# A gated-DeltaNet inference step on eight cores: the decay of the samples' states in four operations instead of one

**Profile.** One profiled execution on the slowest core, in us unless ns is written; L12 is line 12 of the kernel. 1 busy time (PEld: TensorE's weight loads), 2 busy tenths in 40 slices (PEclk: granted clock), 3 DMA queues, 4 the chain that ended last, 5 costly groups with the idle time before them and its releaser, 6 DMA issues. The chain is left out here.

```text
span 1576.5 us, 29312 instructions; the slowest of 8 cores (1557.0 to 1576.5 us)
## 1 busy us (share of the span) xinstructions
PE 1195.9 (76%) x9032; PEld 645.9 (41%) x9032; DVE 813.7 (52%) x1483; ACT 794.8 (50%) x1650; POOL 445.2 (28%) x722
## 2 busy tenths in 40 slices
PE   1322235888888887788798888888887379999997
PEld 1112222444444444445454445545454235444443
DVE  0133352657775675676755747757746211333335
ACT  1044422678767665566756667666545111343343
POOL 1000002333342332352454344524525111111110
PEclk9955557999898898989998889989979589999999
DMA  7622107021021030013032123020306981113113
GB/s 144 114 86 67 55 2 119 8 42 25 15 46 25 15 66 5 21 41 78 17 67 56 58 43 89 7 67 18 85 25 118 184 200 55 42 54 133 54 54 134
DMA packets 59941, 99.81 MB, mean 63 GB/s; under 512 B 13816, under 2 KB 39960, under 8 KB 56208
## 3 DMA queue, kind: packets, MB, share of 16 engines
q0 software_dynamic: 10352, 33.97, 13.6%
q1 hardware_dynamic: 49440, 63.98, 13.1%
HBM read 105.24 MB, written 27.11 MB: 84 GB/s over the span
## 5 line engine op out<-in xcount | busy, mean ns | idle before, releaser
L1244 PE MATMUL ps_B<-sb_hT,sb_wt 128*128 128x512 bf16 x1024 | 278.8, 403 | 24.5 <-DMA sb_wt<-w_head 14.9
L1306 PE MATMUL ps_B<-sb_hT,sb_arena 128*128 128x512 bf16 x1024 | 281.7, 404 | 17.7 <-ACT sb_arena L1470 5.9
L1581 DVE SCALAR_TENSOR_TENSOR sb_arena<-sb_arena,sb_vecs 128x1024 f32<-128x1024 f32 x144 | 202.2, 1405 | 59.3 <-POOL sb_arena L1061 56.3
L1533 ACT ACTIVATE sb_arena<-ps_B 128x256 bf16<-128x256 f32 x224 | 87.6, 394 | 136.5 <-PE ps_B L1353 135.9
L1788 PE MATMUL ps_B<-sb_hT,sb_arena 128*128 128x512 bf16 (+1 forms) x640 | 127.9, 343 | 26.8 <-PEq L962 24.9
L1244 PEld LDWEIGHTS ps_B<-sb_hT,sb_wt 128*128 128x128 bf16 x1024 | 93.3, 102 | 122.5 <-issue 53.9
L1306 PEld LDWEIGHTS ps_B<-sb_hT,sb_arena 128*128 128x128 bf16 x1024 | 93.2, 102 | 112.8 <-issue 45.8
L1840 DVE TENSOR_TENSOR sb_arena<-ps_B,sb_arena 128x512 f32<-128x512 f32 (+1 forms) x66 | 44.8, 678 | 156.4 <-PE ps_B L1788 156.4
L1639 DVE CAST_PREDICATED sb_arena<-sb_mkb,ps_B 128x256 bf16<-128x256 uint16 x160 | 69.1, 432 | 75.3 <-PE ps_B L1363 74.9
L1818 ACT ACTIVATE sb_arena<-ps_B 128x512 bf16<-128x512 f32 (+1 forms) x66 | 38.8, 587 | 128.4 <-PE ps_B L1788 128.3
L681 PE MATMUL ps_B<-sb_ident,sb_arena 128*128 128x128 f32 x128 | 31.1, 424 | 92.6 <-DVE sb_arena L656 92.6
(11 more groups left out here) (287 smaller groups left out, 2509.9 us busy)
## 6 DMA issues: line engine op xcount, KB each, us to landing
sb_arena<-xp SPq DMA_DIRECT2D x32, 512.0 KB, 4.0
sb_wt<-w_head POOLq DMA_DIRECT2D x8, 1024.0 KB, 8.8
sb_arena<-w_bra POOLq DMA_DIRECT2D x32, 256.0 KB, 4.6
S_s<-sb_arena SPq DMA_DIRECT2D x8, 1024.0 KB, 5.1
y_p<-sb_arena SPq DMA_DIRECT2D x16, 512.0 KB, 2.9
sb_wt<-ada_w POOLq DMA_DIRECT2D x6, 1024.0 KB, 12.6
za_scratch<-sb_arena SPq DMA_DIRECT2D x32, 128.0 KB, 2.3
xbs_scratch<-sb_arena SPq DMA_DIRECT2D x32, 128.0 KB, 1.9
```

The source lines that it names most:

```text
L1244: ins = pe.matmul(out=B[0][:, :], lhsT=wt[:, k, j * 128:(j + 1) * 128], rhs=hT[:, k, t0:t0 + 512], start=(k == 0), stop=(k == 7))
L1306: ins = pe.matmul(out=B[1][:, :], lhsT=wA[:, j, k, :], rhs=hT[:, k, t0:t0 + 512], start=(k == 0), stop=(k == 7))
L1533: A.up(act.activation(out=even(z["P"], l), in_=half(X[:, 0:256], l), func=AF.Copy, scale=-1.0), n, name)
L1581: d_c[j].up(dve.scalar_tensor_tensor(out=acc, in0=pres[j][:, t:t + HW], scalar=vecs[:, V_CB + t * 24 + ch:V_CB + t * 24 + ch + 1], in1=acc ...
```

**Old kernel.**

- time, median of 3 runs: 1629.19 us (1574.65, 1629.19, 1669.86)
- profiled execution, its own time: 1578.21 us
- its span on the slowest core: 1576.5 us (cores 1557.0 to 1576.5)
- TensorE matmul busy: 1195.9 us, 76% of the span
- VectorE busy: 813.7 us, 52%
- ScalarE busy: 794.8 us, 50%
- GpSimd busy: 445.2 us, 28%
- granted TensorE clock, mean, slowest core: 0.867

**Reference program.**

```python
# per sample and head: q, k, v (128,), beta, g scalars, S (128, 128)
S = S * exp(g)
S = S + k (outer) beta * (v - k^T S)
o = q^T S
...
new_delta_sample = S          # an output, (128 samples, 8 heads, 128, 128)
```

**Change tried.**

`eg` becomes four operations `eg0` to `eg3`, each over four states (128 x 512), listed in the plan as four steps of 0.95 us where there was one of 3.6 us. Addition `sa{i}` waits for `eg{i}`. The counter of GpSimd's sample steps has three more entries a head.

```diff
-            yield st("pool", k("eg"), 3.6, k("rw"), *([("A", 15, "m", 1)] if h == NH - 1 else []))
+            for i in range(4):
+                yield st("pool", k(f"eg{i}"), 0.95, k("rw"), *([("A", 15, "m", 1)] if h == NH - 1 else []))
...
-                yield st("dve", k(f"sa{i}"), 0.7, k(f"og{i}"), k("eg"))
+                yield st("dve", k(f"sa{i}"), 0.7, k(f"og{i}"), k(f"eg{i}"))
...
-        g_d = count("g_d", "qq kk qk aw w aq qg u kn t qc wm0 wm1 usp ksp km C0 C1 eg")
+        g_d = count("g_d", "qq kk qk aw w aq qg u kn t qc wm0 wm1 usp ksp km C0 C1 eg0 eg1 eg2 eg3")
...
-                                g_.wait_ge(g_d.sem, g_d.at(h - 1, "eg"))
+                                g_.wait_ge(g_d.sem, g_d.at(h - 1, "eg3"))
...
-                        elif name == "eg":
+                        elif name[:2] == "eg":
+                            x = int(name[2])
+                            four = slice(4 * x, 4 * x + 4)
                             g_.wait_ge(p_d.sem, p_d.at(h, "rw"))
-                            tt("eg", Ss, Ss, eg.unsqueeze(2).to_broadcast([128, NS, 128]))
-                            if h == NH - 1:
+                            tt(name, Ss[:, four, :], Ss[:, four, :], eg[:, four].unsqueeze(2).to_broadcast([128, 4, 128]))
+                            if h == NH - 1 and x == 3:
...
-                        dve.wait_ge(g_d.sem, g_d.at(h, "eg"))
+                        dve.wait_ge(g_d.sem, g_d.at(h, f"eg{g}"))
```

**Estimate beforehand.** The prediction took no engine alone to bound the kernel where the change acts. A gain of 4 to 6 us against 0 to 5 us more on GpSimd summed to some 3 us; it forecast 1618 us, range 1562 to 1657.

**Effect.** Change in run time: -1.3%.

The changed kernel takes 1553.7 us (median of 4 runs, lowest 1552.2); the kernel before, in the runs beside it, has its lowest time at 1573.94. The ratio is 0.9866, 95% interval 0.9837 to 0.9895: 1.34% or 21 us faster, clear of the noise, and less than 2%. (In some executions, of either kernel, the cores of one die show a lower granted clock and the time is some per cent longer; the ratios here leave these out, the medians 1629.19 and 1601.92 of before don't, and in later runs its median was 1573.1 to 1576.2.)

The account below looks back on a forecast made before the run.

Parts of the forecast that it names:

- No engine bounds the stage, GpSimd has slack: Fused stage: short waits between TensorE, ScalarE and VectorE; GpSimd waited 40.2 us for the scan's last product at one line.
- Four operations take 3.6 to 4.3 us a head: GpSimd's decay: four quarters replace one operation of 3645 ns, up to 0.65 us more a head, 5 us over eight heads.
- The gain is the earlier additions, 4 to 6 us at the end: Additions after the decay: 1 to 1.5 us earlier a head, 8 to 12 us in all, perhaps half reaching the end.
- The new order may move it by 10 or 15 us either way: Whole stage: the planner sees other steps and durations and orders it anew, 10 or 15 us faster or slower.
- Slower, 1660 us, if the new order makes the prompt's scan wait 4 us more a head: Convolution's GpSimd steps behind quarters, or sample products ahead of projections, delay the scan: 32 us over eight heads, about 1660 us.
- 1618 us, 1562 to 1657: Whole kernel: forecast time and range, the range set by the spread of three earlier times, 1574.65 to 1669.86 us.
- the sum of 3 us: Whole kernel: 4 to 6 us gained by earlier additions against 0 to 5 us more on GpSimd, some 3 us gained.

Follow-up runs that it names:

- the order planned with 3.9 us: Kernel before with only the planned duration of the decay step set to 3.9 us in place of 3.6, still one operation: ratio to before 1.0007.
- the order planned with 3.2 us: Kernel before with only the planned duration of the decay step set to 3.2 us in place of 3.6, still one operation: ratio to before 0.9971.

**Why the prediction was right about the direction and wrong about the cause and the size.**

**The main cause.** The kernel became 1.34% (21 us) faster because VectorE is no longer held up for up to 3.6 us at a time by GpSimd's decay operation, and because the planner, given other steps, ordered the whole stage anew. A hold is a VectorE instruction that takes longer because a GpSimd instruction runs beside it; the profile books it as busy time. In the same order, one copy in the prompt's scan took 3.12 us beside the one operation and 0.56 us beside the first of four. The order of before with four operations gave 0.36% (5.7 us); the new order with one operation gave 0.41% (6.5 us); the new order with four operations, even with all additions waiting for the last, gave 1.21% (19 us), more than the 0.77% of the two parts added. The likely reason: the new order puts a VectorE operation that can be held up under all eight decays (18.3 us of holds with the long operation; 13.5 in the old order, under five or six of them), and the quarters take that away (3.3 us). With the holds under all GpSimd operations counted, cutting the decay took off 5.7 us of them in the old order and 11.8 in the new one, and the kernel became 5.7 and 12.6 us faster. Read the other way, with quarters in both, the new order is worth 0.9964 to 0.9874, 0.9% or 14 us.

In the Trainium skill, "SBUF — State Buffer", section "Who interferes with whom", VectorE and GpSimd are said to share a pair of SBUF ports that one takes for its whole instruction while the other stands still; casts and copies in a two-port mode are said to need it, and so are operations with two SBUF inputs while GpSimd's instruction reads SBUF. The traces agree for the f32 to bf16 cast (3.62 us instead of 0.23, ending 0.09 us after the decay) and for the operation with two SBUF operands (3.69 instead of 1.28), and for the free passage of operations with one input in SBUF and the other in PSUM (0.35, 0.43 and 0.68 us, as always).

Point by point:

- *No engine bounds the stage, GpSimd has slack.* Right as busy shares go, and the step that failed hangs on it: the prediction took GpSimd's time as harmless wherever GpSimd itself waited later, and so put what the decay does to VectorE while it runs at nothing. GpSimd works 9.8 us longer after the change, 6.4 of them in the decay, and the kernel is faster: what mattered was not how long it works but how long one instruction of it is.
- *Four operations take 3.6 to 4.3 us a head.* Sized low: 4 x 1.137 = 4.5 us. Where nothing got in between they took 4.03 together, within the range; beside VectorE's longer operations four that stood together took 5.0 to 6.2. No cost of this shows in the time.
- *The gain is the earlier additions, 4 to 6 us at the end.* This is the term of the sum that failed. It rested on the last head, where the first addition began 1.5 us after the outer products were there, which was read as a wait for the decay. But VectorE had these two ahead of the addition (kernel before, core 7; start us, us, engine, line):

```profile
1222.09 0.35 DVE L1651 SCALAR_TENSOR_TENSOR sb_arena<-sb_arena,sb_egl,ps_B 128x128 f32<-128x128 f32 x1 [2.00 <-PE ps_B L1386]
1222.54 0.40 DVE L1658 CAST sb_arena<-sb_arena 128x128 bf16<-128x128 f32 x1
```

  The second ended at 1222.94, after the decay itself (1222.85), and the addition began at 1223.03: hardly any of the 1.5 us was the wait for the decay. The runs say the same. With the new order and four operations, letting each addition wait for its own quarter and not for the last changed the ratio from 0.9879 to 0.9874, inside either interval. The first addition of the last head did start 1.7 us sooner after the decay's start (2.04 against 3.78 us), but that brought nothing measurable. In place of this term stands the hold under the decay: 9.9 us less of it (13.5 to 3.6). The row that tells it was in the trace of before, a copy whose median is 227 ns and whose longest is 3619 ns, running beside the decay; the prediction looked only at waits, and this is booked as busy.
- *The new order may move it by 10 or 15 us either way.* The size was about right: with quarters on both sides it moved 14 us, with the long operation 6.5 us. The sum left it at zero, since no row gives its sign; that it fell on the faster side is luck. Of the three new orders tried with one operation, the ratios were 0.9959, 0.9971 and 1.0007.
- *Slower, 1660 us, if the new order makes the prompt's scan wait 4 us more a head.* It didn't happen: the last stage begins 23 us earlier and not later.
- *1618 us, 1562 to 1657.* The time was 1553.7, below the range. The level came from the median of three runs of before, 1629.19 us; the lowest of the three, 1574.65, is what that kernel takes in later runs too (medians 1573.1 and 1576.2). From that level the range's lower end left room for a gain of 13 us, and the gain was 21. As a change, 1618 against 1629.19 is 11 us or 0.7% faster, more than the sum of 3 us gives (1626) and less than the 1.34% measured; the prediction doesn't say where the other 8 us come from. The largest chance, 0.68 for within 2%, went to what happened.

What stays open: where the 14 us of the order come from. With quarters in both orders the holds under all GpSimd operations differ by 2.4 us only (49.5 and 47.1). The granted TensorE clock between 240 us and the last stage goes with the order (mean over the cores 0.890 before, 0.892 with quarters in the old order, 0.898 and 0.902 in the new order with one operation and with quarters and one wait); whether that is a cause of the shorter time or follows from it was not tested. Also not tried is whether pieces still smaller than a quarter would gain, or cutting or moving GpSimd's other operations, beside which most of the holds remain: 44.7 us after the change, of which 3.6 are the decay's.

**What to carry to other kernels.**

Where GpSimd works beside VectorE operations of the kinds held up here (casts within SBUF, operations with two SBUF inputs), keep GpSimd's instructions as short as the latency that VectorE's critical chain can bear, and look for the trouble not under waits but in the spread of durations: a line whose longest is 16 times its median. When a change feeds a planner or scheduler that sets priorities from durations, it can change the order of everything; split the experiment into order and operation before believing in either, and don't take the planner's own end for a forecast.

**What the runs showed of the hardware.**

- A VectorE cast of 128x128 f32 to bf16, SBUF to SBUF, takes 227 ns and took up to 3.62 us in the kernel before (4.41 in the order planned with 3.9 us) while a GpSimd product of 128x2048 f32 ran (3.60 us where nothing held it up); beside pieces of 128x512 (1.03 us at the shortest) it took 0.4 to 0.9 us in the new order and 0.5 to 1.06 in the old one. A predicated copy with mask and data in SBUF was held up too: in the order planned with 3.2 us, up to 3.22 us in place of 0.47.

```profile
L1635 DVE COPY_PREDICATED sb_arena<-sb_mkb,sb_arena x32: 435/474/3221, 294.5 to 1185.6; 128x256 bf16<-128x256 uint16 x32
```

- It goes both ways: four GpSimd operations that take 4.03 us together took 6.15 us beside a VectorE operation with two SBUF inputs, which itself took 1.74 us in place of 1.28.
- Every VectorE instruction that took over 27 ns more than the median of its kind, in all eight traces, had a GpSimd instruction beside it.
- Cutting one GpSimd product into four costs little by itself: 4.03 against 3.60 us, 0.14 us for each of the three more.
